# A hybrid decoder layer on one core: in every fourth gate batch GpSimd makes the low half of the next `u` tile, and its gathers are issued batch by batch

## The chip, the cores and the metric

One core of a Trainium2 chip runs the whole program. The metric is the device time of one execution in microseconds (us); the kernel before took 1720.65 us, the median of 3 runs that lay between 1719.52 and 1720.9. Engines are named as the profile names them: PE is TensorE (PEld its weight loads), DVE is VectorE, ACT is ScalarE, POOL is GpSimd, SP is SyncE, which here only issues transfers.

## The reference, cut to what matters

One layer of a decoder is computed for 512 prompt tokens and 64 sample tokens: sliding-window attention beside a convolution module, joined by an output projection, and then PEER, a retrieval of single-neuron experts. All of the change lies in PEER:

```python
q = (xt @ wq).reshape(T, 8, 2, 128)
s = einsum('thpd,hpnd->thpn', q, keys)       # scores against 128 keys per half
ts, ti = top_k(s, 16); ...                   # 16 experts of 16384 for each token and head
gate = softmax(best_s)
hu  = einsum('chkd,cd->chk', take(u, idx), x)
act = gelu(hu) * gate
out = einsum('chk,chkd->cd', act, take(v, idx))
```

## The kernel before, in words

The first part (until about 540 us) does the projections, attention, convolution, output projection, and the scores with their rankings. PEER is then done in two ways at once. The first 384 tokens are done **densely**: PE multiplies all of `u` (128 tiles of 128 experts) by the tokens, ACT applies gelu, and the result goes to HBM. Later it is read back, multiplied by a dense gate matrix, and multiplied by all of `v`. The other 192 tokens are done **sparsely**: GpSimd gathers the rows that they picked, 128 tokens' rows at a time, into a ring of 7 slots (`SLOTS`), and DVE takes each gathered tile (`row`, L1706) in one product (for `u`) or one accumulation (for `v`).

A dense product is done in two halves for accuracy. SP loads a tile of `u` into `raw` (3 buffers, `load_raw`, L449). ACT makes `hi`, its rounded upper half (`high`, L1086 to L1089, 2 buffers). DVE makes `lo = raw - hi` (`low`, L1552 to L1556, 128x1024 elements, 2 buffers) and counts it in the semaphore `s_lo`. PE then does 24 matmuls (`dense_u`, L814 to L825): hi by xh, hi by xl, lo by xh for each of 8 blocks of columns. Only after `lo(n)` is made may SP load `raw` for tile n+3, and behind that, for odd n, it stores a finished pair of gelu tiles (`after_u`, L458 to L463). That store frees the buffer into which ACT writes the gelu of tile n+1.

The stage that the change touches is the **gate stage**, from about 777 to 1122 us. It has 64 batches of 6 tokens (`NBAT`), and each engine runs the same hand-written order batch by batch:

- DVE (L1827 to L1833): the one-hot matrices gA and gB of batch b+2 (`onehots`, L1813 to L1821), then the 2 gathered rows of batch b (3 in two of the batches, `batch_rows`), then the low half of tile n+1.
- ACT (L1254 to L1269): gates applied to gA of batch b+1 (`apply_gates`, 6 small operations, then `s_ag`), the copy of the built gates of batch b out of PSUM (`Gs`, L1265), then `step(n)`: gelu of tile n and `hi` of tile n+2.
- PE (L936 to L947): the gates of batch b (6 products of 128x128, L943), for which gA must have its gates, then `dense_u(n)`.
- SP (L503 to L510): `after_u(n)`, and in every fourth batch, at its end, a wait for the gate copy and its store.
- POOL (L1321 to L1328): all 384 gathers in one loop. Gather r waits until row r-7 has been used (`g_used`).

`u_at(b)` spreads 57 tiles over the 64 batches, so 7 batches (b = 0, 9, 18, 27, 36, 45, 54) have no dense tile.

Before the gathers GpSimd does small additions of 128x192 elements (`chunk_sum`, L1303 to L1311).

Of the kernel before, what the change touches and what calls it, by code (L numbers as in the profile page):

```python
# [6 lines left out]
ALU = mybir.AluOpType  # L7
ACT = mybir.ActivationFunctionType
F32 = mybir.dt.float32
# [25 lines left out]
NKEY = 128  # L35
TOPK = 16
NPICK = PH * TOPK
# [7 lines left out]
SLOTS = 7  # L45
RAWS = 3
# [4 lines left out]
NBAT = DT // BATCH  # L51
# [6 lines left out]
NROW = 3 * NPICK  # L58
# [12 lines left out]
def u_at(b):  # L71

    return U_GATE + U_FIRST + b * (U_TAIL - U_GATE - U_FIRST) // NBAT
# [3 lines left out]
B_ROW0 = ROWS_PICK * DTI  # L77
V_ROW0 = B_ROW0 + 130


def batch_rows(b):

    return B_ROW0 + b * (V_ROW0 - B_ROW0) // NBAT
# [5 lines left out]
def v_rows(n):  # L89

    return V_ROW0 + min(n, V_ROWS_END) * (NROW - V_ROW0) // V_ROWS_END


RANKED = (TA, TB, 0, 1, 2)
# [10 lines left out]
def row_of(r, u, v):  # L105

    table, r = (u, r) if r < UROW else (v, r - UROW)
    return (0, r, table) if r < NPICK else (1, r - NPICK, table)
# [76 lines left out]
def hymba_peer(nc, xT_d, wblk_d, cols_d, maskp_d, masks_d, ident_d, ckT_d, cv_d, state_d, keysT_d, u_d, v_d, uT_d,  # L185
# [14 lines left out]
    with ExitStack() as ctx:  # L200
        def sb(name, shape, dt=F32):
            return ctx.enter_context(nc.sbuf_tensor(name, shape, dt))[:]

        def sem(name):
            return ctx.enter_context(nc.semaphore(name))
# [46 lines left out]
        hi = sb("hi", [P, 2, D], F32R)  # L252
        lo = sb("lo", [P, 2, D], F32R)
        raw = sb("raw", [P, RAWS, D])
        idx = sb("idx", [P, 2, NPICK], I32)
# [36 lines left out]
        ring = sb("ring", [P, SLOTS, D])  # L292
# [81 lines left out]
        s_top = sem("topk_ready")  # L374
# [8 lines left out]
        g_in = [sem(f"row_landed{i}") for i in range(SLOTS)]  # L383
        g_used = sem("row_used")
# [7 lines left out]
        r_in = [sem(f"raw_landed{i}") for i in range(RAWS)]  # L392
        s_hi = sem("hi_ready")
        s_lo = sem("lo_ready")
        s_hud = sem("hu_dense_ready")
        s_ge = sem("gelu_dense_ready")
        s_ges = [sem(f"gelu_stored{i}") for i in range(2)]
# [13 lines left out]
        s_y = sem("acc_done")  # L411
        s_out = sem("y_stored")
        s_o2 = sem("small_outputs_stored")

        def mid(ap):
            return ap.rearrange("p (b s) -> p b s", b=NDB)
# [4 lines left out]
        def _(sp):  # L421
# [27 lines left out]
            def load_raw(s):  # L449

                src = uT_d[s] if s < NKEY else v_d[(s - NKEY) * P:(s - NKEY + 1) * P, :]
                sp.dma_start(raw[:, s % RAWS, :], src).then_inc(r_in[s % RAWS], 16)

            def store_gelu(k):
                sp.wait_ge(s_ge, 2 * k + 2)
                sp.dma_start(ge_d[k], gest[:, k % 2, :]).then_inc(s_ges[k % 2], 16)

            def after_u(n):  # L458

                sp.wait_ge(s_lo, n + 1)  # L460
                load_raw(n + RAWS)
                if n % 2 == 1 and n >= 3:
                    store_gelu((n - 3) // 2)  # L463

            def load_gelu(k):

                sp.wait_ge(s_ges[k % 2], 16 * (k // 2 + 1))
                sp.dma_start(gel[:, k % EP, :], ge_d[k]).then_inc(e_in[k % EP], 16)
# [28 lines left out]
            for n in range(U_TOP):  # L497
                after_u(n)
# [24 lines left out]
            for n in range(NKEY):  # L523
                sp.wait_ge(s_mu, n + 1)
                if n % 2 == 1 and n // 2 + EP < NKEY // 2:
                    load_gelu(n // 2 + EP)
                if n % JG in GL_TILES and n // JG + 1 < NG:
                    load_gates(n // JG + 1, 2 * GL_TILES.index(n % JG))
                if n + RAWS < NKEY:
                    sp.wait_ge(s_lo, NKEY + n + 1)  # L530
                    load_raw(NKEY + n + RAWS)

            sp.wait_ge(s_y, 1)
# [12 lines left out]
        def _(pe):  # L546
# [84 lines left out]
            n = nblk[0]  # L631
# [181 lines left out]

            def dense_u(n):  # L814

                pe.wait_ge(s_lo, n + 1)
                if n >= 2:
                    pe.wait_ge(s_ge, n - 1)
                out = ps[3][:, (n % 2) * 512:(n % 2) * 512 + DT]
                for c in range(DC):  # L820
                    w = slice(c * P, (c + 1) * P)
                    for k, (a, b) in enumerate(((hi, xh), (hi, xl), (lo, xh))):
                        mm = nc.tensor.matmul(out, a[:, n % 2, w], b[:, c, :], start=(c == 0 and k == 0),  # L823
                                              stop=(c == DC - 1 and k == 2))
                mm.then_inc(s_hud, 1)  # L825
# [84 lines left out]
            for m in (NM - 2, NM - 1):  # L910
                bank, n = use[f"scb{m}"]
# [20 lines left out]
            for t in (TA, TB):  # L932
                pair, n = use[f"ht{t}"]
                pe.wait_ge(F[pair], n)

            for b in range(NBAT):  # L936
# [4 lines left out]
                for t in range(BATCH):  # L941
                    c = (t // 3) * 512 + (t % 3) * NKEY
# [13 lines left out]

            for n in range(NKEY):

                pe.wait_ge(s_lo, NKEY + n + 1)
                pe.wait_ge(s_al, n + 1)  # L960
                for t in range(DTI):
                    w = slice(t * P, (t + 1) * P)
                    if n == 0:
                        pe.wait_ge(s_hk, t + 1)
                    for k, (a, b) in enumerate(((ah, hi), (ah, lo), (al, hi))):
                        for h in range(2):
                            mm = nc.tensor.matmul(ps[t][:, h * 512:(h + 1) * 512], a[:, n % 2, w],  # L967
                                                  b[:, n % 2, h * 512:(h + 1) * 512], start=(n == 0 and k == 0),
                                                  stop=(n == NKEY - 1 and k == 2), skip_group_check=True)
                    if n == NKEY - 1 or t == DTI - 1:  # L970
                        mm.then_inc(s_vd, 1)
# [314 lines left out]
        @block.gpsimd  # L1286
        def _(pool):
            chain = [0]

            def link(ins):  # L1290
                chain[0] += 1
                ins.then_inc(s_pd, 1)
                pool.wait_ge(s_pd, chain[0])

            link(nc.gpsimd.memset(onblk[:, :], 0.0))
            for n, (part, value) in enumerate(((on1024[:, :], 1.0 / D), (on512[:, :], 1.0 / (CC * P)),
                                               (onblk[0:HD, 0:HD], 1.0 / HD), (onblk[HD:P, HD:P], 1.0 / HD),
                                               (epst[:, :], EPS))):
                nc.gpsimd.memset(part, value).then_inc(s_ones, 1)
                pool.wait_ge(s_ones, n + 1)  # L1300
            nc.gpsimd.memset(gpad[:, :, 0:PAD], 0.0).then_inc(s_pz, 1)

            def chunk_sum(dst, src, n, made, base=0):  # L1303

                pool.wait_ge(made, base + 2)
                add = nc.gpsimd.tensor_tensor(dst, src(0), src(1), ALU.add)
                for k in range(2, n):
                    link(add)
                    pool.wait_ge(made, base + k + 1)
                    add = nc.gpsimd.tensor_tensor(dst, dst, src(k), ALU.add)  # L1310
                add.then_inc(s_sum, 1)  # L1311

            chunk_sum(rsb[:, 0, :], lambda k: caccb[:, (k - 1) % CC, :], CC, s_conv_b)
            chunk_sum(mgb[:, CC, :], lambda k: mgb[:, CC + k, :], CC, s_sqc, CC)
            chunk_sum(mgb[:, 0, :], lambda k: mgb[:, k, :], CC, s_sqa, CC)
            chunk_sum(mgb[:, CC, :], lambda k: mgb[:, CC + k, :], CC, s_sqcr, CC)
            chunk_sum(xn[:, 0, DT:T], lambda k: xn[:, k, DT:T], DC, s_sqh, DC)

            pool.wait_ge(s_o2, 16 * 15)
            pool.wait_ge(s_top, 2)  # L1320
            for r in range(NROW):  # L1321
                t, c, table = row_of(r, u_d, v_d)
                if r == NPICK:
                    pool.wait_ge(s_top, 4)
                if r >= SLOTS:
                    pool.wait_ge(g_used, r - SLOTS + 1)
                pool.indirect_dma_start(ring[:, r % SLOTS, :], None, table,  # L1327
                                        bass.IndirectOffsetOnAxis(idx[:, t, c:c + 1], 0)).then_inc(g_in[r % SLOTS], 16)  # L1328

        @block.vector  # L1330
        def _(dve):
# [220 lines left out]
            def low(s):  # L1552

                dve.wait_ge(s_hi, s + 1)
                nc.vector.tensor_tensor(lo[:, s % 2, :], raw[:, s % RAWS, :], hi[:, s % 2, :].bitcast(F32),  # L1555
                                        ALU.subtract).then_inc(s_lo, 1)  # L1556
# [22 lines left out]
            for m in range(DC):  # L1579
                bank, n = use[f"woa{m}"]  # L1580
# [166 lines left out]
            bank, n = use["PT7"]  # L1747
            dve.wait_ge(R[bank], n)
            S = Pb[:, 0:768].rearrange("p (j k) -> p j k", j=4)
            bank, n = use["SS"]  # L1750
# [58 lines left out]
            for t in (TA, TB):  # L1809
                pair, n = use[f"ht{t}"]  # L1810
# [16 lines left out]
            for b in range(NBAT):  # L1827
                if b + 2 < NBAT:
                    onehots(b + 2)
                for r in range(batch_rows(b), batch_rows(b + 1)):  # L1830
                    row(r)
                for n in range(u_at(b), u_at(b + 1)):
                    low(n + 1)  # L1833
            for n in range(U_TAIL + 1, NKEY):
                low(n)

# [103 lines left out]
```

## Time and profile before

| what | us |
|---|---|
| median of 3 runs | 1720.65 |
| the profiled execution's own time | 1718.53 |
| its span from first to last instruction | 1716.7 |
| PE busy | 1632.7 (95%) |
| DVE busy | 1441.3 (84%) |
| ACT busy | 782.0 (46%) |
| POOL busy | 570.4 (33%) |

The profiled execution lies 2.1 us below the median of the runs; 1.8 us of its time lie around the span. The busy shares are means over stages with different limits, so the stage that is changed has to be looked at by itself. In the timeline an engine's instruction starts up to a tenth of a microsecond before the one ahead of it has ended, since starts overlap ends; the distance from start to start is what an instruction costs its engine in a row of them.

### The profile page before, as it was taken

The page shows a single profiled execution, that of the slowest core. Times are in us where ns is not written, and L with a number is a line of the kernel's source. Part 1 is how long each engine was busy: PE and PEld are TensorE (multiplying, and loading weights), DVE is VectorE, ACT ScalarE, POOL GpSimd, SP SyncE. Part 2 cuts the span into 40 slices and gives each one's busy share as a digit, 9 for nine tenths or more (in the row PEclk, how much of TensorE's full clock was granted, in tenths as well). Part 3 has the DMA queues.
Part 4 walks back from the last instruction along what each step waited for, and adds up shares of the span by engine and source line. Part 5 has one row for each costly group of instructions (what it writes and reads, how often), then busy time and mean ns, then how long its engine had stood idle before and what let it go on. Part 6 is the DMA issues. An engine that isn't in the chain of part 4 may idle for free.

```text
span 1716.7 us, 22969 instructions
## 1 busy us (share of the span) xinstructions
PE 1632.7 (95%) x8269; PEld 1398.5 (81%) x8269; DVE 1441.3 (84%) x2707; ACT 782.0 (46%) x1310; POOL 570.4 (33%) x414
## 2 busy tenths in 40 slices
PE   8999999989999999999999999998999999999998
PEld 6876555667999999999999999997778778787787
DVE  4488888866876899989999999838989999999897
ACT  4222213321244444348989999843333333333332
POOL 0000000000001344445655655514445445545450
PEclk9999999999999999999999999999999999999999
DMA  6114122134436799988999999999999999999995
GB/s 219 51 49 42 24 74 86 62 118 140 148 117 228 267 314 343 337 314 302 387 390 365 416 390 409 370 329 378 402 403 400 404 402 397 403 403 398 403 387 171
DMA packets 155351, 482.37 MB, mean 281 GB/s; under 512 B 26031, under 2 KB 43119, under 8 KB 153063
## 3 DMA queue, kind: packets, MB, share of 16 engines
q1 hardware_dynamic: 99943, 279.57, 45.5%
q0 software_dynamic: 55296, 201.35, 30.9%
q8 instruction: 66, 1.08, 0.3%
q14 instruction: 46, 0.38, 0.1%
HBM read 426.17 MB, written 54.42 MB: 280 GB/s over the span
## 4 chain that ended last, share of the span: by engine, by line
PE 58%; DVE 21%; DMA 14%; ACT 4%; issue 3%; SPq 0%; POOL 0%; DVEq 0%; ACTq 0%; POOLq 0%
PE ps L823 19%; PE ps L967 15%; DMA raw<-in_v 11%; PE ps L566 6%; PE ps L777 5%; DVE lo L1555 4%; PE ps L582 4%; DVE ring L1720 3%; PE ps L943 3%; DMA gelu_matrix<-gest 3%; ACT hi L1089 2%; DVE caccb L1423 1%; DVE acc L1724 1%; DVE gA L1819 1%; DVE gB L1819 1%
## 5 line engine op out<-in xcount | busy, mean ns | idle before, releaser
L1089 ACT ACTIVATE hi<-raw 128x1024 fp32r<-128x1024 f32 x256 | 270.7, 1057 | 354.4 <-PE ps L967 178.2
L1555 DVE TENSOR_TENSOR lo<-raw,hi 128x1024 fp32r<-128x1024 f32 x256 | 313.2, 1224 | 133.9 <-ACT hi L1089 132.0
L1327 POOL DMA_INDIRECT ring<-in_u,idx x192 | 287.5, 1497 | 413.8 <-DVE hu L1720 251.0
L1327 POOL DMA_INDIRECT ring<-in_v,idx x192 | 270.2, 1407 | 302.8 <-DVE acc L1724 288.5
L823 PE MATMUL ps<-xh,hi 128*128 128x384 f32 x1024 | 351.8, 344 | 10.7 <-DVE lo L1555 10.0
L823 PE MATMUL ps<-xh,lo 128*128 128x384 f32 x1024 | 344.7, 337 | 0.0
L823 PE MATMUL ps<-xl,hi 128*128 128x384 f32 x1024 | 344.6, 337 | 0.0
L967 PE MATMUL ps<-hi,ah 128*128 128x512 f32 x768 | 241.1, 395 | 18.8 <-DVE al L1852 12.3
L1724 DVE SCALAR_TENSOR_TENSOR acc<-ring,hu,acc 128x1024 f32<-128x1024 f32 x192 | 245.6, 1279 | 0.1
L967 PE MATMUL ps<-lo,ah 128*128 128x512 f32 x768 | 238.1, 392 | 0.0
L967 PE MATMUL ps<-hi,al 128*128 128x512 f32 x768 | 237.5, 391 | 0.0
L1720 DVE CUSTOM_DVE_ANT_0 ring<-ring,xtok 128x1024 f32<-128x1024 f32 x192 | 227.9, 1219 | 0.0
L823 PEld LDWEIGHTS ps<-xh,hi 128*128 128x128 f32 x1024 | 194.0, 189 | 15.6 <-DVE lo L1555 15.2
L823 PEld LDWEIGHTS ps<-xl,hi 128*128 128x128 f32 x1024 | 194.0, 189 | 0.0
L823 PEld LDWEIGHTS ps<-xh,lo 128*128 128x128 f32 x1024 | 193.6, 189 | 0.0
L967 PEld LDWEIGHTS ps<-hi,ah 128*128 128x128 f32 x768 | 141.6, 189 | 60.6 <-DVE lo L1555 20.9
L967 PEld LDWEIGHTS ps<-hi,al 128*128 128x128 f32 x768 | 144.8, 189 | 30.6
L967 PEld LDWEIGHTS ps<-lo,ah 128*128 128x128 f32 x768 | 144.8, 189 | 30.6
L1155 ACT ACTIVATE gest<-ps 128x384 f32<-128x384 f32 x128 | 64.3, 502 | 207.9 <-PE ps L823 178.6
L777 PE MATMUL ps<-xn,wring 128*128 128x384 f32 (+1 forms) x512 | 133.4, 415 | 7.6 <-DVE xn L1544 4.1
L1265 ACT ACTIVATE Gs<-ps 128x768 f32<-128x768 f32 x64 | 132.3, 2067 | 0.0
L777 PEld LDWEIGHTS ps<-xn,wring 128*128 128x128 f32 x512 | 89.6, 192 | 44.1 <-issue 9.2
(223 smaller groups left out, 1958.1 us busy)
## 6 DMA issues: line engine op xcount, KB each, us to landing
raw<-in_uT SPq DMA_DIRECT2D x128, 512.0 KB, 7.0
raw<-in_v SPq DMA_DIRECT2D x128, 512.0 KB, 9.0
wring<-in_wblk SPq DMA_DIRECT2D x58, 512.0 KB, 3.5
gelu_matrix<-gest SPq DMA_DIRECT2D x64, 384.0 KB, 8.9
gate_matrix<-Gs SPq DMA_DIRECT2D x16, 1536.0 KB, 8.8
gel<-gelu_matrix SPq DMA_DIRECT2D x64, 384.0 KB, 8.7
Gl<-gate_matrix SPq DMA_DIRECT2D x64, 384.0 KB, 11.0
wring<-in_wblk SPq DMA_DIRECT2D x16, 256.0 KB, 2.6
```

What stands on the lines that cost most here:

```text
L566: mm = nc.tensor.matmul(out[:, a * 512:a * 512 + HALF], w, rhs[:, k, a * HALF:(a + 1) * HALF], start=(k == 0), stop=(k == kc - 1))
L582: mm = nc.tensor.matmul(out[:, 0:rhs.shape[1]], wring[:, n % RING, (cut + k) * P:(cut + k + 1) * P], rhs, start=(k == 0), stop=(k == kc - 1))
L777: mm = nc.tensor.matmul(out[:, 0:w], wring[:, n % RING, k * P:(k + 1) * P], xn[:, k, t0:t0 + w], start=(k == 0), stop=(k == DC - 1))
L823: mm = nc.tensor.matmul(out, a[:, n % 2, w], b[:, c, :], start=(c == 0 and k == 0), stop=(c == DC - 1 and k == 2))
L967: mm = nc.tensor.matmul(ps[t][:, h * 512:(h + 1) * 512], a[:, n % 2, w], b[:, n % 2, h * 512:(h + 1) * 512], start=(n == 0 and k == 0), st ...
L1089: nc.scalar.activation(hi[:, s % 2, :], raw[:, s % RAWS, :], ACT.Copy).then_inc(s_hi, 1)
L1155: nc.scalar.activation(gest[:, k % 2, (n % 2) * DT:(n % 2 + 1) * DT], ps[3][:, (n % 2) * 512:(n % 2) * 512 + DT], ACT.Gelu).then_inc(s_ge, 1)
L1265: nc.scalar.activation(dst, src, ACT.Copy).then_inc(s_gev, 1)
L1327: pool.indirect_dma_start(ring[:, r % SLOTS, :], None, table, bass.IndirectOffsetOnAxis(idx[:, t, c:c + 1], 0)).then_inc(g_in[r % SLOTS], 16)
L1555: nc.vector.tensor_tensor(lo[:, s % 2, :], raw[:, s % RAWS, :], hi[:, s % 2, :].bitcast(F32), ALU.subtract).then_inc(s_lo, 1)
L1720: nc.vector.tensor_tensor_reduce(got, got, xtok[:, t, :], 1.0, 0.0, ALU.mult, ALU.add, hu[:, t, c:c + 1]).then_inc(g_used, 1)
L1724: nc.vector.scalar_tensor_tensor(out=acc[:, t, :], in0=got, scalar=hu[:, t, c:c + 1], in1=acc[:, t, :], op0=ALU.mult, op1=ALU.add).then_in ...
```

## The change

GpSimd makes `lo` of tile n+1 in the batches b = 2, 6, 10, ..., 62 that have a tile n. These are 14 tiles: 66, 70, 73, 77, 84, 88, 91, 95, 98, 102, 105, 109, 116 and 120. It counts them in a semaphore of their own. DVE leaves them out. SP and PE wait for the count of the maker of the tile (and for the other maker's count so far). GpSimd's one loop of gathers becomes a loop by batches: the low half first where there is one, which waits for `hi` of the tile, and then the gathers that the rows of this batch release.

```diff
+POOL_LOW = [_n + 1 for _b in range(2, NBAT, 4) for _n in range(u_at(_b), u_at(_b + 1))]
+
+def lows_by(s):
+    by_pool = sum(n <= s for n in POOL_LOW)
+    return s + 1 - by_pool, by_pool
...
+        def await_low(engine, s):
+            by_vector, by_pool = lows_by(s)
+            engine.wait_ge(s_lo, by_vector)
+            if s in POOL_LOW:
+                engine.wait_ge(s_lp, by_pool)
...
-                sp.wait_ge(s_lo, n + 1)
+                await_low(sp, n)
...
-                pe.wait_ge(s_lo, n + 1)
+                await_low(pe, n)
...
-            for r in range(NROW):
...
+            def gathers(r0, r1):
+                for r in range(r0, min(r1, NROW)):
...
+            gathers(0, B_ROW0 + SLOTS)
+            for b in range(NBAT):
+                for n in range(u_at(b), u_at(b + 1)):
+                    if n + 1 in POOL_LOW:
+                        k = n + 1
+                        pool.wait_ge(s_hi, k + 1)
+                        nc.gpsimd.tensor_tensor(lo[:, k % 2, :], raw[:, k % RAWS, :], hi[:, k % 2, :].bitcast(F32),
+                                                ALU.subtract).then_inc(s_lp, 1)
+                gathers(batch_rows(b) + SLOTS, batch_rows(b + 1) + SLOTS)
+            gathers(V_ROW0 + SLOTS, NROW)
...
                 for n in range(u_at(b), u_at(b + 1)):
-                    low(n + 1)
+                    if n + 1 not in POOL_LOW:
+                        low(n + 1)
```

The waits of SP and PE in the `v` stage are written in the same way and ask for the same work as before.

## Rows read from the trace of the kernel before

**Rows 1.** Busy time and count by engine (PE, PEld, DVE, ACT, POOL), clock, DMA share, GB/s.

```profile
779.00:1119.00 340.00, 320.99 (x2095) 319.00 (x2094) 317.79 (x433) 309.36 (x553) 197.34 (x127) 0.99 0.99 383
```

**Rows 2.** Waits from 780 to 1122 us: total us, times, longest.

```profile
DVE lo L1555 <- ACT hi L1089: 21.0, 22, 6.1
...
ACT gest L1155 <- DMA gelu_matrix<-gest: 14.9, 8, 4.9
...
PE ps L943 <- DVE gA L1819: 10.5, 5, 2.4
...
PE ps L943 <- issue: 6.5, 3, 3.4
...
ACT hi L1089 <- DMA raw<-in_uT: 3.7, 4, 1.3
```

**Rows 3.** Timeline of one steady batch: start us, duration us, engine, line.

```profile
903.18 1.05 ACT L1089 ACTIVATE hi<-raw 128x1024 fp32r<-128x1024 f32 x1
...
904.12 1.86 ACT L1247 ACTIVATE gA<-gA,kT 128x128 f32<-128x128 f32 x6
904.26 1.22 DVE L1555 TENSOR_TENSOR lo<-raw,hi 128x1024 fp32r<-128x1024 f32 x1 [0.18 <-ACT hi L1089]
...
905.40 0.95 DVE L1819 TENSOR_TENSOR gA<-cols_sb,kT 128x768 f32<-128x768 f32 x1
...
906.27 0.95 DVE L1819 TENSOR_TENSOR gB<-cols_sb,kT 128x768 f32<-128x768 f32 x1
...
908.10 1.50 PE L943 MATMUL ps<-gB,gA 128*128 128x128 f32 x12
...
909.35 0.42 PE L823 MATMUL ps<-xh,hi 128*128 128x384 f32 x1
...
909.63 1.86 ACT L1247 ACTIVATE gA<-gA,kT 128x128 f32<-128x128 f32 x6
909.77 1.23 DVE L1555 TENSOR_TENSOR lo<-raw,hi 128x1024 fp32r<-128x1024 f32 x1 [0.26 <-ACT hi L1089]
```

**Rows 4.** Timeline around batch 27, which has no dense tile: ACT, then PE.

```profile
924.82 0.49 ACT L1155 ACTIVATE gest<-ps 128x384 f32<-128x384 f32 x1
...
926.15 1.85 ACT L1247 ACTIVATE gA<-gA,kT 128x128 f32<-128x128 f32 x6
```

```profile
928.10 1.58 PE L943 MATMUL ps<-gB,gA 128*128 128x128 f32 x12 [1.98 <-DVE gA L1819]
```

**Rows 5.** The clock after the longest gap: timeline of PE, then the stretch's windows row.

```profile
878.88 2.60 PE L943 MATMUL ps<-gB,gA 128*128 128x128 f32 x12 [3.39 <-issue]
```

```profile
877.00:883.00 6.00, 4.12 (x19) 4.15 (x20) 5.27 (x8) 6.00 (x15) 3.79 (x3) 0.72 0.99 397
```

**Rows 6.** DVE's longest wait of the stage, from its timeline.

```profile
1116.99 1.23 DVE L1555 TENSOR_TENSOR lo<-raw,hi 128x1024 fp32r<-128x1024 f32 x1 [6.05 <-ACT hi L1089]
```

**Rows 7.** GpSimd's smallest operation (groups by line), then one addition (timeline).

```profile
L1299 POOL MEMSET epst<- 128x1 f32 x1 | 0.1, 103 | 0.1
```

```profile
293.06 0.59 POOL L1310 TENSOR_TENSOR rsb<-rsb,caccb 128x192 f32<-128x192 f32 x1 [38.13 <-DVE caccb L1423]
```

**Rows 8.** A DVE operation of two SBUF inputs, alone and beside that addition (timeline).

```profile
163.57 1.23 DVE L1388 TENSOR_TENSOR Pb<-Pb,st 128x1024 f32<-128x1024 f32 x1
...
293.23 1.50 DVE L1388 TENSOR_TENSOR Pb<-Pb,st 128x1024 f32<-128x1024 f32 x1
```

**Rows 9.** Two gathers of the steady batch: timeline of POOL.

```profile
903.21 1.68 POOL L1327 DMA_INDIRECT ring<-in_u,idx  x1 [2.34 <-DVE hu L1720]
905.19 1.11 POOL L1327 DMA_INDIRECT ring<-in_u,idx  x1 [0.30 <-issue]
```

**Rows 10.** Transfers issued from 780 to 1122 us: count, KB each, median us to landing.

```profile
raw<-in_uT SPq DMA_DIRECT2D x56, 512.0 KB, 10.5
...
gelu_matrix<-gest SPq DMA_DIRECT2D x28, 384.0 KB, 11.9
ring<-in_u,idx POOLq DMA_INDIRECT x122, 9.8
```

More of the change, by code:

```diff
@@ L394, in hymba_peer @@
         s_lo = sem("lo_ready")
+        s_lp = sem("lo_of_pool_ready")
         s_hud = sem("hu_dense_ready")
@@ L529, in _ @@
                 if n + RAWS < NKEY:
-                    sp.wait_ge(s_lo, NKEY + n + 1)
+                    await_low(sp, NKEY + n)
                     load_raw(NKEY + n + RAWS)
@@ L957, in _ @@
             for n in range(NKEY):
-                pe.wait_ge(s_lo, NKEY + n + 1)
+                await_low(pe, NKEY + n)
                 pe.wait_ge(s_al, n + 1)
@@ L1320, in _ @@
             pool.wait_ge(s_top, 2)
-            for r in range(NROW):
[L1322 to L1328, printed above, removed]
+            def gathers(r0, r1):
+                for r in range(r0, min(r1, NROW)):
+                    t, c, table = row_of(r, u_d, v_d)
+                    if r == NPICK:
+                        pool.wait_ge(s_top, 4)
+                    if r >= SLOTS:
+                        pool.wait_ge(g_used, r - SLOTS + 1)
+                    pool.indirect_dma_start(ring[:, r % SLOTS, :], None, table,
+                                            bass.IndirectOffsetOnAxis(idx[:, t, c:c + 1], 0)).then_inc(g_in[r % SLOTS], 16)
+            gathers(0, B_ROW0 + SLOTS)
[8 more added lines that the diff above has]
+            gathers(V_ROW0 + SLOTS, NROW)
         @block.vector
```

## The prediction

> **What bounds the kernel now.** I read the busy times of the gate stage first, since all of the change lies in it: in 340 us PE is busy 321.0, DVE 317.8, ACT 309.4, and the transfers all the time (0.99 of 16 engines) [rows 1]. Four resources are near their limit, so the question is which of them PE waits for. The waits say: PE is idle 10.5 us ahead of the gate products "for gA" and 6.5 us for "issue"; for `lo` it never waits in this stage, or there would be such a row [rows 2]. The name gA must be read with care. In batch 27, which has no dense tile, PE starts its next gate products at 928.10 after 1.98 us of idleness, and ACT's gates on gA (6 operations from 926.15, 1.85 long) end at 928.00 [rows 4]. DVE had made that gA a batch earlier. So PE waits for ACT, and ACT could not be earlier: gelu, `hi` and gates follow each other from 924.82. PE has too little to do in a batch without a tile, some 2 us of it in each of the seven. That is most of the 19 us (340 less 321.0) that PE stands still. In every other batch PE is the bound: `lo` comes each 5.51 us (904.26 to 909.77), and DVE idles some 0.3 us ahead of it, waiting for `hi` [rows 3].
>
> DVE is thus not on the path that sets the end. Its ledger matters: 21.0 us idle ahead of `lo` in the stage [rows 2], of which 6.05 are one wait at its very end [rows 6], so 15 us are left before it.
>
> **What DVE loses.** 14 low halves at 1.14 us (start to start, 904.26 to 905.40 [rows 3]): 16.0 us. Nobody on the path waits for them; worth 0 by itself.
>
> **What GpSimd gains.** 14 subtractions of 128x1024. Its nearest row is an addition of 128x192 at 0.59 us; its smallest operation takes 0.103 [rows 7]. With 0.10 fixed, an element costs 0.49/192 = 2.55 ns and the subtraction 2.61 + 0.10 = 2.7 us. Proportionally it would be 3.15; the least is DVE's 1.14. I take 2.7, since the addition is the same kind of operation. The Trainium skill (GPSIMD Engine Reference, Elementwise side-by-side cycle accounting) measures 4497 ns for 2048 elements; half of that would be an estimated 2.25 us, and the ledger below would be the lighter for it.
>
> **What the two do to each other.** An operation of DVE with two SBUF inputs took 1.23 us alone and 1.50 beside GpSimd's addition [rows 8]. The addition ran until 293.65, 0.42 us into it, and DVE lost 0.27, two thirds of the overlap. GpSimd gives way too: the gather at 905.19 ends at 906.30, just as DVE begins gB (906.27 [rows 3, 9]); it looks as if it got in at the boundary at 905.40, 0.9 us earlier. So GpSimd's low half starts at the next boundary of DVE's work, at most 1.14 us after `hi`, and costs DVE between two thirds of 2.7 (1.8 us) and all of it. Almost everything DVE does in a batch has two inputs. Against the 1.14 it saves, DVE loses 0.7 to 1.6 us net for each: over the 13 ahead of the last wait 9 to 20 us, against 15 idle. A deficit of up to 5 us is softened by margins: gB of batch b+2 is done at 907.22 and ACT takes gA at 909.63, 2.4 us later (3.3 from gA itself); `lo` is done at 905.48 and dense work on it starts at 909.35 [rows 3]. I take the nearer row, two thirds: nothing reaches PE. The other end costs 5 - 2.4, about 3 us. The Trainium skill (SBUF — State Buffer, Who interferes with whom) has the second of the two fully blocked until the first is done. By that rule the ledger ends at this costlier end, +3; the trace's row comes to two thirds of it.
>
> **Is the low half in time?** `hi` ends at 904.23; a boundary up to 1.14 later and 2.7 of work give 908.1, and PE wants it at 909.35 [rows 3]. It is in time by 1.2 us: 0. With the extra waits on PE and SP (14 each, issued while they wait anyway) also 0.
>
> **What stands behind it on GpSimd.** The gathers of the batch, which began at 903.21 and 905.19 [rows 9], now begin about 908 and 910, 5 us later. Their slots are used 3.5 batches on, 19.3 us; less the 9.8 of a landing [rows 10] and 0.4 of issue, 9 us were spare. 4 remain, and DVE never waited for a row. 0. GpSimd's day in such a batch is 2.8 for two gathers, their 0.3 gaps and 2.7, below 5.51 with two light batches after it.
>
> **What stands behind it on SP.** `raw` of the tile three on, and for the six odd tiles (73, 77, 91, 95, 105, 109) a gelu store, are issued 1.6 to 2.7 us later. From `lo`'s end at 905.48 to the `hi` that needs that load (903.18 + 16.5) are 14.2 us against 10.5 to land; for the gelu buffer 13.4 against 11.9 [rows 3, 10]. The load keeps a margin of about 1 to 2; the store falls behind its median by up to 1.2. ACT then starts late, which PE does not see up to 2 us (gates end at 905.98, PE takes them at 908.10 [rows 3]), except where a batch without a tile follows. There PE sees all of it. That holds for tile 70 and 102 (loads) and nearly for 77 and 109 (stores): four places, mostly 0 and seldom 2 us. I take +1.5 in all; the ends are -2 (ACT's waits for transfers, 18.6 us in all [rows 2], fall elsewhere) and +8.
>
> Sum against the profiled 1718.53: 0 + 0 + 0 + 1.5 = 1720.0. The median stands 2.1 us above that execution, so against the 1720.65 of the runs I forecast 1722. What a measurement of this kernel can tell from no change is about 0.2%, 3.4 us: "same" is 1717.2 to 1724.1.
>
> **Rivals.**
> 1. *DVE becomes the bound* (slower). Place: gA, rows and `lo` all late after each of GpSimd's low halves. Price: proportional 3.15 us, wholly blocking: 13 x 2.0 = 26 less 15 idle less 2.4 margin = +9, 1729. It decides from a net loss of 1.4 us for each (18/13) on. For it: DVE's ledger, 317.8 of 340 [rows 1]. Against: the two thirds of [rows 8].
> 2. *SP's issue behind a late `lo`* (slower). Two of the four places become gaps of 1.5 to 2 us longer. A gap of 3.39 us was followed by a granted clock of 0.72 of 2.4 GHz over 6 us, part of it at the lower level of 1.2, and by gate products of 2.60 instead of 1.50 us [rows 3, 5]. So each adds some 1.7 + 1.1, and the tile behind it about half a microsecond: +6, 1727. For it: the store's thin margin; against: only 12 such waits in 56 tiles before [rows 2].
> 3. *Faster.* DVE, ahead by a low half, makes the next `lo` earlier where it lags after a batch without a tile, SP issues sooner, and the gap of 3.39 with its slow clock shrinks to the common 2: 1.4 + 1.1 + 0.5, and the one of the last batch likewise: -6, 1715. For it: ACT's 18.6 us of waits for transfers [rows 2]; against: the transfers are saturated [rows 1], so relief at one comes out of another.
> 4. *GpSimd starves.* DVE's work without the low half takes 5.51 - 0.3 - 1.14 = 4.0 us and would last from 904.1 to 908.1 [rows 3]. If GpSimd got in only where DVE idles, `lo` would be done at 910.8, 1.5 us after PE's need, 14 times: +21, 1742. Against: the gathers get in at boundaries [rows 9].
>
> **How the numbers follow.** The forecast has 0.50, rival 1 0.12, rival 2 0.18, rival 3 0.15, rival 4 0.05. Slower is 1 + 2 + 4 = 0.35, faster 0.15, same 0.50. The range goes from rival 3's 1715 to 1731, past rivals 1 and 2; outside are the fourth and the tails. The forecast alone would be 1718 to 1725.
>
> **What would show it.** Right: PE's gaps still only in front of the gate products of the batches after 0, 9, ..., 54, about 2 us each; 14 subtractions on POOL of 2.5 to 3.5 us; next to each one DVE operation stretched to 2 or 3 us; DVE's idle time ahead of `lo` near 6 to 15 us; no wait of PE for `lo`. Wrong: rows "PE L823 <- lo"; gaps over 2.7 us with a clock below 1.00 in number; POOL subtractions over 4 us; or DVE unstretched and the gaps of PE shorter, which would make it faster.

## The result, and the profile after

The changed kernel took 1729.91 us (median of 8 runs) against 1720.78 for the kernel before (8 runs). The ratio is 1.0045 with a 95% interval of 1.0032 to 1.0057, so it is slower by 0.45% (the quotient of the two medians, 1.0053, lies inside the interval). One of the 8 executions of the kernel before took 8109 us; without it their median is 1720.65. The time lies in the stated range, on the side that had a chance of 0.35, not in the "same" that was forecast.

The busy times of the gate stage, in the columns of [rows 1]:

```profile
777.00:1130.00 353.00, 331.84 (x2137) 329.77 (x2136) 337.45 (x426) 315.38 (x557) 239.78 (x142) 0.98 0.97 371
```

DVE has 14 instructions fewer and is busier than before; POOL is busier by about the 38.5 us of the 14 subtractions. The transfers' share fell from 0.99 to 0.97 and PE's granted clock from 0.99 to 0.98. The waits of the stage, to be read against [rows 2]:

```profile
POOL lo L1355 <- ACT hi L1106: 42.2, 12, 6.1
...
ACT gest L1172 <- DMA gelu_matrix<-gest: 14.4, 8, 3.1
...
PE ps L960 <- issue: 11.3, 6, 4.8
DVE lo L1585 <- ACT hi L1106: 8.3, 9, 1.8
...
PE ps L960 <- DVE gA L1849: 6.9, 3, 2.5
...
ACT hi L1106 <- DMA raw<-in_uT: 5.4, 5, 2.7
...
PE ps L960 <- DVE gB L1849: 2.9, 1, 2.9
```

GpSimd stands still for 42.2 us ahead of its low halves, waiting for `hi`, and behind it stand the gathers. PE still never waits for `lo` in this stage. ACT's waits for transfers are nearly the same in sum, 14.4 + 5.4 = 19.8 us against 18.6 [rows 2]; what changed is where they fall. PE's gaps ahead of the gate products are still there, four of them longer than before: 4.80 us behind batch 18 (before 3.39), 3.40 behind batch 27 (1.98), 2.93 behind batch 54 (1.98), 2.51 behind batch 45 (1.98). One in the last batch is shorter, 0.40 against 2.77. The two longest (timeline of PE, next to [rows 4, 5]):

```profile
881.76 2.90 PE L960 MATMUL ps<-gB,gA 128*128 128x128 f32 x12 [4.80 <-issue]
...
932.68 2.90 PE L960 MATMUL ps<-gB,gA 128*128 128x128 f32 x12 [3.40 <-issue]
```

```profile
880.00:886.00 6.00, 4.24 (x20) 4.27 (x21) 3.56 (x5) 6.00 (x14) 2.62 (x2) 0.72 1.03 419
```

Behind both of these gaps the 12 gate products take 2.90 us, not 1.5, and the window around the first has a mean granted clock of 0.72. The first of the two is made by ACT, and ACT by a load (timeline of ACT):

```profile
875.66 0.49 ACT L1172 ACTIVATE gest<-ps 128x384 f32<-128x384 f32 x1 [0.35 <-PE ps L840]
878.85 1.06 ACT L1106 ACTIVATE hi<-raw 128x1024 fp32r<-128x1024 f32 x1 [2.70 <-DMA raw<-in_uT]
879.82 1.85 ACT L1264 ACTIVATE gA<-gA,kT 128x128 f32<-128x128 f32 x6
```

The gates on gA end at 881.67 and PE goes on at 881.76. The second is made in the same way, but by a gelu store: ACT waits 2.69 us for it until 924.41, and with no tile in batch 27 PE has no work that hides the delay. There the transfers run short too: their share in the 6 us from 930 is 0.69.

**Where the 12.0 us of the two profiled executions lie.** First and last start of three lines of PE, before (gate products, transposes behind the gate stage, `v` products) and after:

```profile
L943 PE MATMUL ps<-gB,gA x768: 272/276/554, 778.1 to 1121.3; 128*128 128x128 f32 x192
...
L952 PE MATMUL ps<-ident_sb,hT x24: 272/273/273, 1127.3 to 1129.8; 128*128 128x128 f32 x24
...
L967 PE MATMUL ps<-hi,ah x768: 388/390/767, 1164.6 to 1711.1; 128*128 128x512 f32 x192
```

```profile
L960 PE MATMUL ps<-gB,gA x768: 272/275/552, 777.4 to 1126.2; 128*128 128x128 f32 x192
...
L969 PE MATMUL ps<-ident_sb,hT x24: 272/273/273, 1130.5 to 1133.1; 128*128 128x128 f32 x24
...
L984 PE MATMUL ps<-hi,ah x768: 387/389/763, 1170.5 to 1722.7; 128*128 128x512 f32 x192
```

The gate stage (778.1 to 1127.3, now 777.4 to 1130.5) became 3.9 us longer, from 349.2 to 353.1. Of that, 2.2 are idleness of PE ahead of its gate products (19.0 us before, 21.2 now); the other 1.7 fit the longer gate products and the lower clock behind the long gaps. The last dense tiles behind it became 2.7 us longer (37.3 to 40.0); ACT waited for two gelu stores there, and before for one. The `v` stage, which the change leaves as it was, was 6.1 us longer (552.1 to 558.2, from its first product to the end of the span); the start had moved by -0.7. In a second profile of the changed kernel (below) the three parts were 353.4, 40.5 and 553.5 us. Most of the `v` stage's 6.1 is therefore of that one execution. What the two profiles agree on is 4 us in the gate stage and 3 behind it.

**What GpSimd and DVE did to each other.** The 14 subtractions took 2.39 to 3.19 us, mean 2.75. DVE's groups in the stage (columns: busy us, mean ns, idle us before):

```profile
L1750 DVE CUSTOM_DVE_ANT_0 ring<-ring,xtok 128x1024 f32<-128x1024 f32 x129 | 163.4, 1301 | 1.5 <-DMA ring<-in_u,idx 1.5
L1849 DVE TENSOR_TENSOR gB<-cols_sb,kT 128x768 f32<-128x768 f32 x62 | 67.6, 1091 | 0.0
L1849 DVE TENSOR_TENSOR gA<-cols_sb,kT 128x768 f32<-128x768 f32 x61 | 66.8, 1095 | 3.7 <-PE ps L960 3.2
L1585 DVE TENSOR_TENSOR lo<-raw,hi 128x1024 fp32r<-128x1024 f32 x43 | 52.4, 1219 | 8.6 <-ACT hi L1106 8.3
```

Before, the means were 1219, 952 and 954 ns. The rows lost 129 x 82 ns = 10.6 us, gB and gA 8.6 each, one accumulation 1.7: 29.5 us, or 2.1 for each subtraction. DVE saved 14 x 1.14 = 16.0 and lost 29.5. It still had 13.8 us of idleness ahead of these groups.

A pair of rows shows how (timelines of POOL and of DVE, changed kernel):

```profile
901.57 3.06 POOL L1355 TENSOR_TENSOR lo<-raw,hi 128x1024 fp32r<-128x1024 f32 x1 [2.64 <-ACT hi L1106]
```

```profile
902.27 3.17 DVE L1849 TENSOR_TENSOR gB<-cols_sb,kT 128x768 f32<-128x768 f32 x1
```

The subtraction ends at 904.63, 2.36 us after this operation of DVE began, and DVE's operation ends 0.81 us behind that, though it is one of 0.95 us. In 13 of the 14 places the subtraction ends 2.32 to 2.36 us after the start of the stretched operation, whatever its own length. So the length that the profile gives holds two parts: 0.1 to 0.8 us until DVE's running operation is over, then about 2.35 us of subtracting, and DVE's next operation becomes longer by all of these but 0.14 us.

### The profile page after: what moved, and what is told of

Its sections match the earlier page's. It is cut to its first block, busy times and chain, and to the rows that moved or that the text cites. A ratio compares the mean times of both kernels' runs of the same rounds, so it can differ in the third digit from the quotient of the medians.

```text
span 1728.7 us, 22983 instructions
## 1 busy us (share of the span) xinstructions
PE 1637.8 (95%) x8269; PEld 1400.8 (81%) x8269; DVE 1455.2 (84%) x2693; ACT 782.7 (45%) x1310; POOL 618.7 (36%) x428
## 4 chain that ended last, share of the span: by engine, by line
PE 53%; DVE 26%; DMA 12%; ACT 4%; issue 4%; SPq 0%; POOL 0%; DVEq 0%; ACTq 0%; POOLq 0%
PE ps L984 17%; PE ps L840 14%; DMA raw<-in_v 8%; DVE ring L1750 6%; PE ps L583 6%; PE ps L794 5%; DVE lo L1585 5%; PE ps L599 4%; DMA gelu_matrix<-gest 2%; PE ps L960 2%; ACT hi L1106 2%; DVE gA L1849 2%; DVE gB L1849 2%; DVE acc L1754 2%; DVE caccb L1453 1%
## 5 line engine op out<-in xcount | busy, mean ns | idle before, releaser
L1346 POOL DMA_INDIRECT ring<-in_u,idx x192 | 291.1, 1516 | 347.5 <-DVE hu L1750 177.3
L1585 DVE TENSOR_TENSOR lo<-raw,hi 128x1024 fp32r<-128x1024 f32 x242 | 296.0, 1223 | 125.4 <-ACT hi L1106 115.9
L1346 POOL DMA_INDIRECT ring<-in_v,idx x192 | 276.5, 1440 | 290.1 <-DVE acc L1754 283.1
L1750 DVE CUSTOM_DVE_ANT_0 ring<-ring,xtok 128x1024 f32<-128x1024 f32 x192 | 238.8, 1274 | 1.5 <-DMA ring<-in_u,idx 1.5
```

Source lines behind the costliest of these rows:

```text
L1750: nc.vector.tensor_tensor_reduce(got, got, xtok[:, t, :], 1.0, 0.0, ALU.mult, ALU.add, hu[:, t, c:c + 1]).then_inc(g_used, 1)
```

## The experiments

Each kernel ran beside the kernel before on the same chip; the ratio is to that. "Gate stage" is the time from the first gate product to the first transpose in its profile; before it is 349.2 us.

**GpSimd reads, but makes no low half.**

```diff
-                    if n + 1 not in POOL_LOW:
-                        low(n + 1)
+                    low(n + 1)
...
-  nc.gpsimd.tensor_tensor(lo[:, k % 2, :], raw[:, k % RAWS, :], hi[:, k % 2, :].bitcast(F32), ALU.subtract)
+  nc.gpsimd.tensor_tensor(<tsv, unused here>, xh[:, 0:4, 0:256], xl[:, 0:4, 0:256], ALU.subtract)
```

> DVE makes all low halves, as before, and GpSimd at the 14 places subtracts two other tiles of 1024 elements into an unused one: it costs what it costs DVE, but no low half comes from GpSimd. Lock theory (the loss is what GpSimd's reading takes from DVE): DVE loses about 14 x 1.8 = 25 us and saves none of its 16, so its 21 us of idleness in the gate stage are used up and more; 1733 to 1745, slower than the changed kernel (1729.9). Issue theory (the loss is that SP gets the low half 1.6 to 2.7 us later and issues load and gelu store late): DVE's low halves are nearly on time, 1720 to 1725.

Measured: 1731.06 us, ratio 1.0053 (1.0033 to 1.0072), gate stage 358.2. It lies between the two ranges: 6 us above the issue theory's, 2 below the lock theory's. PE's waits for `lo` appear (5.2 us in 6 times), so DVE's own low halves are not all on time here, and this kernel alone does not separate the two theories. The next one does.

**GpSimd is busy as long, but reads nothing.** These stand in place of the subtraction, each waiting for the one ahead of it, and DVE makes all low halves.

```diff
+  for i in range(3):
+      nc.gpsimd.memset(<tsv, unused here>, 0.0)
```

> DVE makes all low halves, and GpSimd at the 14 places does three memsets of 1024 elements (about 0.92 us each), so that it is busy as long as with a low half but reads nothing. Lock theory: no DVE operation is stretched and the time is that of the kernel before, 1719 to 1723. Gather theory (the loss is that gathers start 3 to 5 us late): as the changed kernel, 1727 to 1732.

Measured: 1728.69 us, ratio 1.0042 (1.0023 to 1.0061), gate stage 356.1. DVE's groups:

```profile
L1749 DVE CUSTOM_DVE_ANT_0 ring<-ring,xtok 128x1024 f32<-128x1024 f32 x129 | 152.8, 1223 | 1.0 <-DMA ring<-in_u,idx 1.0
L1584 DVE TENSOR_TENSOR lo<-raw,hi 128x1024 fp32r<-128x1024 f32 x57 | 70.0, 1227 | 29.9 <-ACT hi L1104 26.7 <-issue 3.0
```

No operation of DVE is stretched, DVE idles 29.9 us ahead of `lo`, and a loss of nearly the same size is there all the same. It needs neither the reading, nor a late DVE, nor a low half that GpSimd makes: both the lock theory and the issue theory fall as the main cause. What this kernel shares with the change is that the gathers of these batches come late. DVE waits 1.0 us in all for a gathered row, so it is not the rows themselves that are missed. That left the other transfers, which share the saturated engines with the gathers.

**Only a hold of the gathers.** Nothing is given to GpSimd; its gathers of batch b, for b = 2, 6, ..., wait for the gate copy of b. In a second kernel those of b = 3, 7, ... do. `POOL_LOW` is empty in both.

```diff
+                if b % 4 == 2:
+                    pool.wait_ge(s_gev, b + 1)
                 gathers(batch_rows(b) + SLOTS, batch_rows(b + 1) + SLOTS)
```

> No work of GpSimd is added and DVE makes all low halves; only the gathers of the batches 2, 6, 10, ... wait until the gate copy of that batch is made, some 3 to 5 us later than now. Transfer theory (what costs in the change is the place of the gathers among the transfers: held back in these batches they run in a bunch into the gate store, the load and the gelu store of the next batch): slower than before by 4 to 9 us, 1725 to 1730, with no stretched DVE operation. Lock and issue theories: no change, 1719 to 1723.

> The same hold, for the gathers of the batches 3, 7, 11, ..., whose gate copy is what the gate store waits for: the store is then issued ahead of the held gathers. Transfer theory: faster than before, 1710 to 1717, though no work has moved to GpSimd. If the gain of the shifted change came from DVE's relief: no change, 1719 to 1723.

Measured: hold in 2, 6, ...: 1726.32 us, ratio 1.0034 (1.0013 to 1.0055), gate stage 357.7. Hold in 3, 7, ...: 1710.77 us, ratio 0.9946 (0.9927 to 0.9965), gate stage 339.6. One semaphore wait, a batch earlier or later, is slower or faster than before, each clear of noise and with DVE unstretched in both. GpSimd's timeline and then SP's, in the kernel that holds in 2, 6, ...:

```profile
904.85 0.96 POOL L1346 DMA_INDIRECT ring<-in_u,idx  x1 [9.19 <-ACT Gs L1282]
906.12 1.99 POOL L1346 DMA_INDIRECT ring<-in_u,idx  x1 [0.30 <-issue]
908.41 1.43 POOL L1346 DMA_INDIRECT ring<-in_u,idx  x1 [0.30 <-issue]
```

```profile
909.60 0.33 SPq L526 DMA_DIRECT2D gate_matrix<-Gs  x1
```

and in the one that holds in 3, 7, ...:

```profile
905.12 1.14 POOL L1346 DMA_INDIRECT ring<-in_u,idx  x1 [6.90 <-ACT Gs L1282]
```

```profile
904.88 0.33 SPq L526 DMA_DIRECT2D gate_matrix<-Gs  x1
905.25 0.63 SPq L469 DMA_DIRECT2D raw<-in_uT  x1
905.92 2.19 SPq L473 DMA_DIRECT2D gelu_matrix<-gest  x1
```

In the first, three held gathers are issued in the 5 us ahead of the gate store, and the load and gelu store are issued behind it. In the second the store is issued 0.2 us ahead of the first held gather. In the changed kernel it is as in the first: gathers at 904.77, 906.57 and 908.84, the gate store at 910.75. ACT's waits for transfers answer to it (first the hold in 2, then in 3):

```profile
ACT gest L1172 <- DMA gelu_matrix<-gest: 24.5, 8, 5.0
```

```profile
ACT gest L1172 <- DMA gelu_matrix<-gest: 8.5, 6, 2.1
```

With 8.5 us of them instead of 14.9 [rows 2], and none for a load, PE's only gaps in the stage are the seven behind the batches without a tile, 1.98 to 2.50 us each, and its clock stays at 1.00. The sum of these waits does not give the time by itself (14.4 us in the change, 17.0 in the kernel with the lowest median, below); it matters whether PE has work while ACT waits.

The timelines of all kernels can be counted for this. In the mean over the gate stores until 1115 us, the gathers issued within 6 us on either side of a store are 4.3 before; 5.3 to 5.9 in the change, its repeat, the reads, the memsets and the hold in 2, 6, ..., all slower; and 3.5 to 4.2 in those that are faster by the place alone (the change in 3, 7, ... and in 0, 4, ..., the memsets and the hold in 3, 7, ...). With 5 or 8 us in place of 6 the kernels fall into the same three groups, with 10 they do not. This was counted after the results were known, and it is no experiment of its own. In the change in 0, 4, ... the gathers ahead of a store are no fewer than before (2.3 against 2.1 within 6 us), but those behind it are (1.2 against 2.2), so it is not only what is issued ahead of the store that counts.

**The same memsets one batch later.**

```diff
-POOL_LOW = [_n + 1 for _b in range(2, NBAT, 4) ...]
+POOL_LOW = [_n + 1 for _b in range(3, NBAT, 4) ...]
```

> The memsets of 2.8 us on GpSimd again, now in the batches 3, 7, 11, ...; DVE makes all low halves. Transfer theory: faster than before, 1710 to 1717, where the same memsets one batch earlier were slower (1728.7). Theory that GpSimd's occupation costs wherever it lies: 1727 to 1730. Relief theory: 1719 to 1723.

Measured: 1715.07 us, ratio 0.9975 (0.9963 to 0.9987), gate stage 342.2. The same work of GpSimd costs 0.42% in one place and gains 0.25% in the next.

**The change itself in other batches.** The same edit of the range, on the changed kernel: 3, 7, 11, ... and 0, 4, 8, ....

> The change with its batches moved by one (3, 7, 11, ... instead of 2, 6, 10, ...; 15 tiles instead of 14). In these batches SP waits for the gate copy before it can ask for the low half, so a low half that is 2 us late delays no load. Issue theory: most of the loss is gone, 1721 to 1725. Lock theory: the loss stays and is a little larger, 1729 to 1733.

> The change in the batches 0, 4, 8, ... (14 tiles): the held gathers come right behind the gate store, the load and the gelu store of that batch and a whole round ahead of the next gate store. Transfer theory: not slower than before, 1712 to 1721. Theory that GpSimd's occupation costs wherever it lies: 1727 to 1732.

Measured: in 3, 7, ...: 1710.07 us, ratio 0.9935 (0.9916 to 0.9955), gate stage 344.1. In 0, 4, ...: 1714.05 us, ratio 0.9955 (0.9939 to 0.9971), gate stage 342.9. DVE is stretched as in the change (gA from 954 to 1310 ns in the first), and both are faster than before. The first was expected to tell issue from lock, and both theories were wrong: neither had a gain of 11 us in it. The second fell into the range of the transfer theory.

**Gathers first.** The changed kernel with the order in its batches turned round.

```diff
+                gathers(batch_rows(b) + SLOTS, batch_rows(b + 1) + SLOTS)
                 for n in range(u_at(b), u_at(b + 1)):
                     if n + 1 in POOL_LOW:
...
-                gathers(batch_rows(b) + SLOTS, batch_rows(b + 1) + SLOTS)
```

> The changed kernel with one edit: in its batches GpSimd issues the batch's gathers ahead of the low half, not behind it. The gathers are on time again and the low half is about 2 us later still. Transfer theory: most of the loss goes, 1718 to 1724. Issue theory (a late low half makes SP late): worse than the changed kernel, above 1732.

Measured: 1724.98 us, ratio 1.0019 (1.0001 to 1.0038), just above the range for the transfer theory and far from the issue theory's. Beside the change's 1.0045 it looks like half of the loss, but the intervals overlap, and the gate stage of its one profile, 354.4 us, is no shorter. It rules the issue theory out; it does not confirm the other by itself. With the gathers of the batch on time (4.4 around a gate store, as before) the gate stage should have been near 349, so some of the change's loss may have another cause, such as the stretched DVE. DVE's rows were stretched more here (mean 1419 ns).

**PE's gaps of 2 us.** The kernel before, with an edit of ACT's order alone:

```diff
+            ahead = [b + 2 for b in range(NBAT - 2) if u_at(b + 1) == u_at(b + 2)]
...
-                if b + 1 < NBAT:
+                if b + 1 < NBAT and b + 1 not in ahead:
                     apply_gates(b + 1)
...
+                if b + 2 in ahead:
+                    apply_gates(b + 2)
                 for n in range(u_at(b), u_at(b + 1)):
                     step(n)
```

> The kernel before, with one edit in ACT's order: where the next batch has no dense tile, ACT applies the gates of the batch behind it ahead of gelu and hi of this one. If PE's gaps of about 2 us in front of these gate products come from ACT's gates, as I read them, 6 of the 7 gaps go to below 0.5 us and with them 8 to 14 us: 1707 to 1713. If they come from DVE's one-hots, as the profile names them, nothing changes: 1719 to 1723.

Measured: 1714.13 us, ratio 0.9966 (0.9951 to 0.9982), gate stage 342.4. The gaps are ACT's and not DVE's, but the gain is 7 and not 8 to 14: PE's idleness fell only from 19 to 14 us. ACT waited 20.3 us for gelu stores; two of the old gaps are still there behind batches 27 and 36 (1.94 and 1.95 us), and others of 1 to 2 us stand in other places.

**Both together, without and with GpSimd's low halves.**

> Both edits that were faster together: GpSimd's low halves in the batches 3, 7, 11, ..., and ACT's gates ahead of gelu where the next batch has no tile. If their gains are of different gaps (transfers against ACT's order), they add up: 7 + 11, 1701 to 1706. If both remove the same gaps: 1708 to 1712.

> Nothing on GpSimd but its gathers: those of the batches 3, 7, 11, ... are held until the gate copy, and ACT's gates run ahead where the next batch has no tile. With the hold alone PE had only the gaps of 2 us in front of the batches behind those without a tile; they should now go, and DVE has none of the stretched operations that the shifted change with the same edit had. Transfer theory and my reading of the gaps together: 1698 to 1704, the fastest of all. If the gates' edit gains nothing beside the hold: 1709 to 1712.

Measured: low halves on GpSimd in 3, 7, ... with the gates ahead: 1710.14 us, ratio 0.9942 (0.9924 to 0.9960); no better than the low halves alone. The hold in 3, 7, ... with the gates ahead: 1705.83 us, ratio 0.9923 (0.9904 to 0.9943), the lowest median of all, though above the 1704 that I had put as its upper end, and with an interval that overlaps those of the others near it. The waits of the first suggest why it stands back:

```profile
PE ps L840 <- DVE lo L1588: 4.6, 6, 2.0
ACT gest L1172 <- DMA gelu_matrix<-gest: 4.4, 5, 1.5
```

There PE does wait for `lo`, and DVE idles 0.6 us ahead of it in the whole stage. With ACT's order and the transfers mended, DVE is on the path there, and what GpSimd's reading takes from it can cost time; the two ratios are too close to show how much. In the second kernel DVE has 5.4 us left, is unstretched, and the gate stage is down to 333.1 us.

**The changed kernel again.**

> The changed kernel once more, for a second profile. In the first one the gate stage was 3.9 us longer than before and the v stage, in which nothing is changed, 6.1 us. If the v stage's part is of that execution alone: v stage 551 to 554 us here, the gate stage 353 to 358, and the median again 1727 to 1731. If the change lengthens the v stage: 556 or more.

Measured: 1727.65 us, ratio 1.0040 (1.0022 to 1.0058); gate stage 353.4, the tiles behind it 40.5, `v` stage 553.5 us.

## Why the prediction was right or wrong, point by point

The time fell into the range, but the forecast was "same" at 1722, and it is slower by more than 0.2%; the step that failed is the one on what stands behind the low half on GpSimd. The range reaches up to 1731 for the sake of rivals 1 and 2, whose causes are not the one found, so that it holds the time is in part luck.

- **What bounds the stage.** Right: PE does not wait for `lo`, and its gaps behind the batches without a tile end with ACT's gates, whatever the profile names. The edit of ACT's order showed it.
- **GpSimd's price.** 2.7 us from the 192-element addition; measured 2.75 in the mean. The match is in part luck: the prediction counted the wait for DVE's running operation apart from the 2.7, and in the 2.75 it is contained. The work itself took about 2.35. The estimate from the Trainium skill (GPSIMD Engine Reference, Elementwise side-by-side cycle accounting), 2.25 us, is lighter than any of the 14 lengths, but within 5% of that part.
- **What DVE loses.** Two thirds of the length (1.8 us) was taken; it was 2.1. A share was the wrong form: in [rows 8] the loss was the overlap of 0.42 us less 0.15, and here it is 2.35 less 0.14. That is blocking of the whole but for a seventh of a microsecond, which agrees with the Trainium skill (SBUF — State Buffer, Who interferes with whom). The memsets, which read nothing, stretched nothing. The ledger still closed: 13 x 1.0 us net is less than the 15 idle, and PE has no wait for `lo`. Whether the stretched operations cost PE something by other ways is not shown: the two kernels with and without reading differ by 2.4 us (1731.06 and 1728.69), and their intervals overlap.
- **Is the low half in time.** Right: no wait of PE for it in the stage.
- **What stands behind it on GpSimd: this step failed.** I worked out that the gathers would be issued 5 us late, asked whether DVE would miss a row, found 4 us to spare and wrote 0. DVE hardly missed rows (1.5 us). The sum of GpSimd's day was wrong too: two gathers of 2.8, two gaps of 0.3 and 2.7 are 6.1 us and not below 5.51, so the gathers of the next batches come late as well (in the changed kernel six are issued back to back from 904.77 to 915.15). And the gathers do not only serve DVE, they take part in transfers that are busy all the time [rows 1], and I did not ask whom they would now be in front of. A hold of the gathers in the same batches, and nothing else, costs 0.34%; memsets there cost 0.42%; the change costs 0.45%.
- **What stands behind it on SP.** Given +1.5 us as the likely loss. As the main cause it is refuted by the memsets, beside which DVE makes every `lo` unstretched, and by the kernel with the gathers first, whose low half is later still and whose loss is not larger. The kind of place that it named, gaps behind batches without a tile that grow and then lose clock, is where the gate stage's time goes: this was rival 2, whose +6 is near to the measured 7.7 (0.45%), but with another cause for the late transfer than the one it gave. Of its four places the gap behind tile 70's (batch 9) did not grow, and the one behind batch 27, which it did not name, grew by 1.4 us.
- **The rivals.** DVE as the bound (rival 1) did not come in the change; PE's waits for `lo` came in the faster kernel with the gates ahead. GpSimd did not starve. Rival 3, fewer and shorter gaps by way of the transfers, is what happens when the same change is made one batch later.

That the place of the gathers in the period of four batches decides between slower and faster is shown by the pair of holds and the pair of memsets. That it works by the gathers crowding around the gate store is what the timelines and counts of all the kernels fit, but it is argued. How the transfers behind it are delayed, packet by packet, was not measured. A hold costs 0.34% and the change 0.45%, with overlapping intervals, and the gathers-first kernel leaves room for a second, smaller cause. Why the last dense tiles are slower by 3 us in the changed kernel (and also in several faster ones: 38 to 40 us) stays open.

## What to carry to other kernels

Where transfers are busy nearly all the time, moving their issue by a few microseconds is a change of its own, and its price is not found by asking whether the consumer of that transfer is late: ask which other transfer now stands behind it, and who waits for that one. Before giving work to an engine that also issues transfers, try the delay alone, by a wait on a semaphore at the place where the work would stand, in each place of the period; here that is a line to write, spans from 0.34% slower to 0.54% faster, and its better place gains about as much as the moved work gains there (0.65%, overlapping intervals). A second engine's help is worth something only where the helped engine is the bound, and in this kernel it was a net loss even for that engine (2.1 us taken for 1.14 given), since GpSimd's reading blocked it. A length in the profile can hold waiting: compare its end with the start of the operation that it hinders.

## What the runs showed of the hardware that was not expected

- A subtraction of 128x1024 by GpSimd took 2.39 to 3.19 us, of which about 2.35 lay behind the end of DVE's running operation, and lengthened DVE's two-input operations by 2.1 us in the mean; 42 memsets of 128x1024 (0.96 us each) lengthened them by 1 to 4 ns in the mean.
- Behind PE's gaps of 2.77 us and more in the stage (2.77 and 3.39 before, 2.93, 3.40 and 4.80 after) the 12 gate products took 2.16 to 2.90 instead of 1.5 us, and the granted clock was lower (0.72 over the 6 us around the longest, the levels being 1.2 and 2.4 GHz). The length of the gap alone does not decide it. Gaps of 3.40 us were followed by 1.58 us and a clock of 1.00 in the hold in 2, 6, ... (at 931.86) and in the kernel with the gathers first (928.40); gaps of 1.98 and 2.06 were followed by 2.84 and 2.90 us in the kernel with the reads (1034.70) and in the one with the gates ahead (901.42). So the 1.1 us that rival 2 added for each long gap is a cost that may or may not come.
- With the transfers' share at 0.99 before and a fixed amount to move, one wait ahead of the gathers in every fourth batch moved the gate stage from 349 us to 340 or to 358, by its place alone.
